# HGRN2 recurrence of a fused two-block kernel: where the steps that make the level arrays stand in the order of work

### What does this kernel compute?

```python
q, z_f, z_b, v, g = jnp.split(h @ w_in, 5, axis=-1)
q = silu(q)
# per direction, head and chunk of 64:
logf = logaddexp(log(lb), log1p(-lb) + log_sigmoid(z)); k = (1 - lb) * sigmoid(-z)
bcum = cumsum(logf)
o_inter = (q * exp(bcum)) @ state
scores[t, s] = sum_k q[t, k] * exp(bcum[t, k] - bcum[s, k]) * k[s, k]      # s <= t
o = o_inter + scores @ v
state = exp(b_last) * state + (k * exp(b_last - bcum)).T @ v
# both directions are added, normed per head, scaled, times silu(g), then @ w_out
```

### Which lines change?

`lv` now means PE's scores alone. New kinds of steps stand for the rest: `up` (VectorE's `step_up` and ScalarE's swap), `place`, `blk` (ScalarE's block copies), `x128e` (ScalarE's copy of x128's scores). `merged` gives each a place: up0 after turn 2, up1 after turn 5, up2 after turn 7, up3 after 11, up4 after 13, up5 after 17, up6 after 19, up7 after lv6. PE's visits keep their turns. `step_up(h, 0)` waits in addition until the sum of both keys (`H.kk`) is written, since it overwrites what that is made from. In head 7 the steps follow each other as before, but for `blk` 5, which moves from lv6's step into x128's.

```diff
     def scores(h):
-        return [("diag", h)] + [("lv", h, l) for l in range(7)] + [("x128", h), ("x256", h), ("pv", h)]
-
-    def visits(h):
-        a = [("nsum", h - 1)] if h else []
-        return [[], a + [("diag", h), ("lv", h, 0)], [("lv", h, 1), ("lv", h, 2)], [("lv", h, 3), ("lv", h, 4)],
-                [("lv", h, 5), ("lv", h, 6)], [("x128", h), ("x256", h)], [("pv", h)], [("ns", h)]]
+        levels = [[("lv", h, l), ("up", h, l)] + ([("place", h, l - 1)] if 0 < l < 6 else []) for l in range(7)]
+        return [[("diag", h)]] + levels + [[("blk", h, 5), ("x128", h), ("up", h, 7), ("blk", h, 6), ("x128e", h)], [("x256", h)], [("pv", h)]]
 
     def merged(h, more):
 
-        turns, steps, held = project(h, 3) + project(h + 1, 0, 1, 2), [], [("g", h, 2)]
-        for visit, n in zip(visits(h), (4, 6, 6, 6, 5, 4, 1, 0)):
-            steps.append(visit + held)
-            held = []
+        up = [[("up", h, l)] for l in range(8)]
+        place = [("place", h, l) for l in range(5)]
+        first = ([("nsum", h - 1)] if h else []) + [("diag", h), ("lv", h, 0)]
+        order = [([("g", h, 2)], 2), (up[0], 2), (first, 1), (up[1] + place[0:1], 2), (up[2], 3),
+                 ([("lv", h, 1), ("lv", h, 2)], 1), (up[3] + place[1:3], 2), (up[4], 3),
+                 ([("lv", h, 3), ("lv", h, 4)], 1), (up[5] + place[3:5], 2), (up[6], 3),
+                 ([("lv", h, 5), ("lv", h, 6)], 0), (up[7] + [("blk", h, 5), ("blk", h, 6)], 5),
+                 ([("x128", h), ("x128e", h), ("x256", h)], 4), ([("pv", h)], 1), ([("ns", h)], 0)]
+        turns, steps = project(h, 3) + project(h + 1, 0, 1, 2), []
+        for step, n in order:
+            steps.append(step)
             for _ in range(n):
...
-    last = [[x] for x in scores(7)]
+    last = scores(7)
...
-        elif kind == "lv":
+        elif kind == "up":
             act_swap(act, P, *step[1:])
-            if step[2] == 6:
-                act_blocks(act, P, step[1], 5)
-        elif kind == "x128":
-            act_swap(act, P, step[1], 7)
-            act_blocks(act, P, step[1], 6)
-            b = banks.bank(step)
-            act.wait_ge(*banks.full(step))
+        elif kind == "blk":
+            act_blocks(act, P, *step[1:])
+        elif kind == "x128e":
+            key = ("x128", step[1])
+            b = banks.bank(key)
+            act.wait_ge(*banks.full(key))
...
         dve.wait_ge(*((Z.up, 8 * h + l) if l else (Z.w, 2 * h + 2)))
+        if l == 0:
+            dve.wait_ge(Z.ds, h + 1)
...
-        elif kind == "lv":
-            h, l = step[1:]
-            step_up(h, l)
-            if 0 < l < 6:
-                place(h, l - 1)
-        elif kind == "x128":
-            step_up(step[1], 7)
+        elif kind == "up":
+            step_up(*step[1:])
+        elif kind == "place":
+            place(*step[1:])
```

### What does the profiler show before the change?

The page is one execution under the profiler, slowest core; times in us unless marked ns, Lnnn a source line. Parts: engine busy times, 40 slices in busy tenths (PEclk is TensorE's granted clock), DMA queues, the critical chain, the costliest instruction groups (busy, mean ns, idle before and its releaser), DMA issues.

```text
span 2021.1 us, 26446 instructions
## 1 busy us (share of the span) xinstructions
PE 1935.2 (96%) x10928; PEld 1519.6 (75%) x10928; DVE 1163.7 (58%) x1900; ACT 765.0 (38%) x1088; POOL 0.2 (0%) x4
## 2 busy tenths in 40 slices
PE   8999999999999999999999999888888999999997
PEld 5676787888888766678888887766666678888886
DVE  4357577656554698676566545465666665343444
ACT  5665545322323311543323233334433544132231
POOL 0000000000000000000000000000000000000000
PEclk9999999999999999999999999999998999999999
DMA  6112211555452254235554532111111123322311
GB/s 251 63 42 90 99 43 53 211 205 195 180 221 94 69 168 138 73 119 199 190 208 169 206 102 89 63 64 43 64 43 46 61 84 105 104 87 101 104 63 42
DMA packets 41263, 229.87 MB, mean 114 GB/s; under 512 B 6260, under 2 KB 7316, under 8 KB 15672
## 3 DMA queue, kind: packets, MB, share of 16 engines
q1 hardware_dynamic: 40184, 226.59, 31.9%
q10 hardware_dynamic: 960, 1.60, 0.2%
HBM read 217.38 MB, written 2.11 MB: 109 GB/s over the span
## 4 chain that ended last, share of the span: by engine, by line
PE 86%; DVE 6%; ACT 5%; issue 2%; DMA 0%; DVEq 0%; ACTq 0%
PE ps L669 23%; PE ps L670 22%; PE ps L671 22%; ACT wh L141 2%; PE ps L1184 2%; PE ps L1324 1%; PE ps L997 1%; PE ps L1019 1%; DVE wl L2029 1%; PE ps L1289 1%; PE ps L733 1%; PE ps L1311 1%; PE ps L737 1%; DVE cy L2521 1%; PE ps L734 1%
## 5 line engine op out<-in xcount | busy, mean ns | idle before, releaser
L669 PE MATMUL ps<-hh,wh 128*128 128x512 f32 x1330 | 542.6, 408 | 7.0 <-DVE hl L2460 5.2
L670 PE MATMUL ps<-hl,wh 128*128 128x512 f32 x1330 | 524.5, 394 | 0.0
L671 PE MATMUL ps<-hh,wl 128*128 128x512 f32 x1330 | 524.1, 394 | 0.0
L2029 DVE TENSOR_TENSOR wl<-raw,wh 128x2048 fp32r<-128x2048 f32 (+2 forms) x187 | 340.5, 1825 | 152.3 <-ACT wh L141 152.2
L141 ACT ACTIVATE wh<-raw 128x2048 fp32r<-128x2048 f32 (+1 forms) x168 | 282.7, 1688 | 335.0 <-PE ps L671 253.0
L669 PEld LDWEIGHTS ps<-hh,wh 128*128 128x128 f32 x1330 | 253.8, 191 | 71.2 <-issue 11.4
L671 PEld LDWEIGHTS ps<-hh,wl 128*128 128x128 f32 x1330 | 253.6, 191 | 54.7
L670 PEld LDWEIGHTS ps<-hl,wh 128*128 128x128 f32 x1330 | 254.1, 191 | 52.4 <-issue 3.4
L2116 DVE SCALAR_TENSOR_TENSOR xT<-ps,mod,xT 128x512 f32<-128x512 f32 (+1 forms) x84 | 60.2, 723 | 149.8 <-PE ps L671 149.4
L669 PE MATMUL ps<-ffnHh,wh 128*128 128x512 f32 x256 | 99.6, 389 | 0.0
L670 PE MATMUL ps<-ffnHl,wh 128*128 128x512 f32 x256 | 99.6, 389 | 0.0
(11 more groups left out here) (435 smaller groups left out, 2584.7 us busy)
## 6 DMA issues: line engine op xcount, KB each, us to landing
raw<-in_m SPq DMA_DIRECT2D x64, 1024.0 KB, 5.0
raw<-in_ada SPq DMA_DIRECT2D x48, 1024.0 KB, 4.9
raw<-in_ffn SPq DMA_DIRECT2D x32, 1024.0 KB, 6.9
raw<-in_hin SPq DMA_DIRECT2D x20, 1024.0 KB, 4.8
raw<-in_win SPq DMA_DIRECT2D x10, 1024.0 KB, 7.0
raw<-in_cin SPq DMA_DIRECT2D x8, 1024.0 KB, 5.2
cus<-cu SPq DMA_DIRECT2D x112, 66.0 KB, 2.1
raw<-in_cw SPq DMA_DIRECT2D x4, 1024.0 KB, 4.9
```

The costliest lines, as they stand in the source:

```text
L669: pe.e.matmul(out, wh[:, k, c], xh(k), start=i == 0, stop=False)
L670: pe.e.matmul(out, wh[:, k, c], xl(k), start=False, stop=False)
L671: t = pe.e.matmul(out, wl[:, k, c], xh(k), start=False, stop=i == n - 1)
L2029: t = dve.e.tensor_tensor(P.WL[p % NSPLIT][:, k, :], P.raw[n % NRAW][:, k, :], P.WH[p % NSPLIT][:, k, :].bitcast(F32), ALU.subtract)
```

### What were the times without the change?

| | us |
|---|---|
| median of three runs | 2028.05 |
| lowest, highest | 2021.58, 2029.11 |
| profiled execution: its time | 2023.0 |
| profiled execution: its span | 2021.1 |

### What happened to the run time?

New time over old: 0.9755, so faster.

The changed kernel takes 1976.47 us (median of four runs, 1973.88 to 1980.18), the kernel before 2027.6 us over four runs. The ratio is 0.9755, 95% interval 0.9728 to 0.9781: 2.45% faster. The profiled execution took 1973.88 us with a span of 1971.7, 49.4 less than before.

The account below looks back on a forecast made before the run. PE was busy for 96% of the span, so only its waits and low clock could be gained: 42.2 - 4.5 - 4.9 + 0.6 + 12 = 45.4 us, forecast 1982 us, range 1974 to 1991, chance 0.78.

Parts of the forecast that it names:

- Removed waits: Stage of seven heads: PE's waits before level and x256 scores go, 42.2 us in sum if all is in time.
- the one told at the start: Before lv2: VectorE's gate product and ScalarE's 1.90 us high half of weights ahead of its swap; PE waits 2.17 us.
- The new wait at turn 9: Turn 4's low half of weights, now behind up0, makes PE wait 0.65 us per head, 4.5 us in seven.
- 0.5 to 0.7 us: Sign of being right: a wait this long before turn 9's first matmul in each head, released by the weights' low half.
- 0.9 over: Turn 20's low half of weights is ready at 1395.4, 0.9 us before PE needs it at turn 25 (1396.3).
- Head 4: Its norms delay PE's sc: new waits of 2.8 and 2.1 us, together 4.9, against 9.8 removed.
- Clock: Outside head 4, 12 us of low-clock loss come back once the waits go; bounds 0 and 12.
- rival 1: The stage's clock stays low though the waits go: gain 33.4 us, time 1994.7 us; chance 0.11.
- Tail: Head 7: a block copy now behind a weight split saves PE's 0.64 us wait for its low half; gain 0.6 us.
- Rivals 2 and 3: Rival 2: the chain is late anyway, half of waits and clock loss stay; gain 18 us, time 2010; chance 0.08.
- just in time: lv2 may start at 1383.06 and PE reaches it at 1383.1, so its wait goes with little to spare.
- Rival 3: Slower: level work ahead of the low halves at turns 4 and 20 starves PE, 67 against 54 us; 2041 us; chance 0.03.

Follow-up runs that it names:

- The halves: half_low and half_high: the changed kernel with only up0 to up2, or only up3 to up7, made early; 2000.98 and 1986.96 us.
- split_late: Kernel before the change, with only ScalarE's high half of weights moved from turn 1 to turn 3 of a projection; 2005.26 us, ratio 0.9915.
- up0_late: Changed kernel with up0 after turn 4 instead of turn 2, behind the low half of weights; 1976.19 us, ratio 0.9765.
- fill: Kernel before the change, with matmuls nobody reads put into PE's waits before lv2 and lv4; 2007.14 us, ratio 0.9918.
- half_low: Changed kernel with only up0 to up2 made early, up3 to up7 again in the visits of their scores; 2000.98 us, ratio 0.9896.
- half_high: Changed kernel with up0 to up2 back in the visits of diag, lv1 and lv2, up3 to up7 early; 1986.96 us, ratio 0.9824.
- low_late: Changed kernel with turn 4's low half of weights (VectorE, 1.22 us) moved behind turn 6, so behind up1 and place 0; 1993.59 us, ratio 0.9854.

### Why was the prediction right?

The forecast was 45.4 us; the stage gave 49.5, and the profiled executions differ by 49.1. The mechanism was the forecast one, and the two large terms, waits and clock, came near their sizes. Most of what the sum missed is head 4.

- **Removed waits.** 42.2 us forecast, and all of them went: L1289's 38.1 and L1311's 4.1 us have no row after. The halves show that each had its own cause outside heads 4 and 6, and `split_late` that lv2's was the one told at the start, gate product and split together.
- **The new wait at turn 9.** 0.65 us forecast, and right in its parts: the low half ends 3.98 us after head 2's diag (3.95 forecast), turn 9 starts 0.58 us late (0.55), and lv1, the next visit, starts 5.66 us after diag instead of 5.01 before, so 0.65 in all. The rows give 0.40 to 0.46 per head, 3.0 us in seven, since idle time misses a part of it; for that reason they also miss the sign "0.5 to 0.7 us" that the prediction asked for.
- **Turn 25.** The step "0.9 over" failed: the low half of turn 20 ends 18.11 us after the head's diag instead of the forecast 17.75 (turn 12's was 0.3 late already, 11.48 for 11.15), and PE starts turn 25 after 18.26 instead of 18.65. On PE's side the working took 2.17 and 2.45 us off for lv2 and lv4, by the idle rows; from start to start they cost 2.34 and 2.64 (lv1 to lv2 2.62 before and 0.28 after, lv3 to lv4 2.91 and 0.27). The changed kernel has no slack there, which `up0_late` shows by its 0.36 us. In head 6, with `part` and `low` on VectorE, PE waited 0.80 us that the sum didn't have: the working passed these steps over.
- **Head 4.** 4.9 us of new waits forecast, 2.65 + 0.18 measured. The first is the forecast one (2.8). The second was forecast at 2.1, but PE came to its second `sc` 2.1 us later than forecast: right behind the first wait, from 1439.4 to 1442.7, it ran at a granted clock of 0.50, which cost about 1.5 us (12.2 us for eight such stretches, by `fill`); the rest is open. The head gained 7.7 us instead of 4.3.
- **Clock.** 12 us outside head 4; `fill` measured 12.2 there before. It is back at 1.00 in every head but head 4. The term was worked out from one pair of heads only, yet it was right by size and by cause, so rival 1 falls.
- **Tail.** 0.6 us forecast. The wait before L1362 is gone, and the time was there: PE's last norm (L810, L813 after) starts 421.1 us after head 7's diag instead of 421.9. The end of the program gave it back, since the clock fell some microseconds sooner there, and the last eight matmuls took 2.05 us instead of 1.13 (before, then after):

```profile
2009.59 0.74 PE L810 MATMUL ps<-nrm_sq,con 128*32 128x128 f32 x8 [0.73 <-ACT nrm_sq L141]
2011.87 1.13 PE L835 MATMUL ps<-R,few 128*128 128x128 f32 x8 [1.54 <-DVE R L2064]
```
```profile
1959.29 0.74 PE L813 MATMUL ps<-nrm_sq,con 128*32 128x128 f32 x8 [0.73 <-ACT nrm_sq L141]
1961.58 2.05 PE L838 MATMUL ps<-R,few 128*128 128x128 f32 x8 [1.54 <-DVE R L2066]
```

  In `half_low` and `half_high`, where these matmuls take 1.13 us, the time after head 7's diag is 432.6 and 432.5 us.
- **Rivals 2 and 3.** lv2 was just in time, as the prediction said: its arrays were finished 0.6 us before it started, and all of that came from the new wait; `up0_late`, without the wait, holds lv2 by 0.23 us. Rival 3 is far off: with 1.9 us more ahead of turn 9's weights, `low_late` is still faster than the kernel before.
- **Slips that changed nothing.** What the prediction says of the rule in the Trainium skill speaks for rival 1 (the clock stays low), not for "the second rival"; and the moved `place` copies are 35 in the seven heads, not 15.

By the idle rows the sum is 42.2 - 3.0 - 2.8 - 0.8 + 12.2 + 1.3 (head 4's clock, 2.8 before by `fill`, an estimated 1.5 for its one stretch after) = 49.1 of 49.5 us. By heads the forecast was 28.5 us from the waits of the six other heads, 12 from their clock and 4.3 from head 4; measured were 29.6, 12.2 and 7.7.

The rule of the Trainium skill, page "TensorE: Matmul & The Clock Gate", section "HAM oscillation — how this bites in real kernels", warns of idle gaps longer than these. The runs here show that shorter ones aren't free: outside head 4 the waits of 2.2 to 3.1 us cost 12.2 us of low clock in `fill`'s comparison, and the measurement decides.

### What carries over to other kernels?

Where an in-order engine makes something for a consumer, put the making one visit ahead, lay the new order over the old trace item by item, and look for the user of whatever it was moved past: that is late next (here halves of weights, by 0.6 us). Price a wait of the matmul engine with the low clock that follows it, here 15 us beside 42 us of waits. Take what a wait costs from start to start of the instructions around it; the idle time in a row can be less. When a wait goes and the time stays, look for the engine without gaps, and take work out of its stretch.

### What did the runs show of the hardware that was not expected?

- Of the waits of PE of 2.2 us and more in this stage, not all are followed by low clock: of 14 in the kernel before ten were, of seven of 2.5 us in `low_late` four, and head 2 before the change had two without any. In this stage waits up to 1.1 us were never followed by it.
- Matmuls that nobody reads, put into a wait, kept the clock at 1.00 and gave 0.8% by themselves (`fill`, ratio 0.9918).
